# A decoder trunk on eight cores: two convolutions and one norm moved to other steps of the schedule

## What was changed

The input projection runs its 12 groups in another order (`IN_ORDER`): the groups of RG's input, then those of the short convolution, then the rest. The RG and short convolutions, which stood in the chain, stand beside the input projection. The chain's steps are shifted, RG's recurrence stands beside HG's states, and the down-projection half steps are spread by a list, `DN_AFTER`. The FFN's norm is a step "R" of its own, inserted behind the first of the four PG steps; it uses the bank `po[1]` and a buffer `rsF` of its own. For that, the gate projection's input moves from `hyF` to `hyP`, a part of `a_buf`.

```diff
+IN_ORDER = (0, 1, 2, 9, 10, 11, 3, 4, 5, 6, 7, 8)
-F_WEIGHTS = ([[]] + [[G_UP(j)] for j in range(FC)] + ...
+F_WEIGHTS = ([[G_UP(j)] for j in range(FC)] + ...
+DN_AFTER = (2, 3, 5, 6, 7, 8, 9, 9, 10, 10, 11, 12, 13, 13, 14, 15, 16, 17)
...
     if s < M_CHAIN:
-        return 1 + 22 * (s - 3) // 9
+        return F_DN * (s - 3) // 9
     if s < M_OUT:
-        return F_DN + 16 * (s - M_CHAIN + 1) // CHAIN
+        return F_DN + DN_AFTER[s - M_CHAIN]
...
+            if s == 0 and 0 < k <= NTL:
+                out.insert(len(out) - 3 if k > 1 else len(out), ("R", k - 1, 0))
...
+    rsF = sb("rsF", [128, TT], F32)
+    hyP = a_buf[:, 8:16, :]
+    EVICT = ((0, 1), (2,), (3, 4, 5), (18, 19), (20, 21), (), (6, 7), (8,), (9, 10, 11), (12, 13), (14, 15), (16, 17))
...
 # TensorE: the chain
-                if 4 <= s < 7:
-                    c = s - 4
-                    e.wait_ge(s_u16, 3 * t + c + 1)
+                if 3 <= s < 6:
+                    c = s - 3
+                    e.wait_ge(s_u16, t + 1)
...
-                if s == 7:
+                if s == 6:
                     e.wait_ge(s_kd, t + 1)
...
-                if 12 <= s < 15:
-                    c = s - 12
+                if s in (11, 12, 14):
+                    c = (11, 12, 14).index(s)
                     e.wait_ge(s_S, 3 * t + c + 1)
...
+        def norm_f(t):
+            e.wait_ge(s_y, 8 * t + 8)
+            for k in range(KC):
+                e.wait_ge(s_fsq, 8 * t + k + 1)
+                i_ = mm(po[1][:], onesD[:], sqF[k], k == 0, k == KC - 1)
+            i_.then_inc(s_frg, 1)
...
-                    i_ = mm(pst[:], wv[:, k, 128 * (n % 2):128 * (n % 2) + 128], hyF[:, k, :], k == 0, k == KC - 1)
+                    i_ = mm(pst[:], wv[:, k, 128 * (n % 2):128 * (n % 2) + 128], hyP[:, k, :], k == 0, k == KC - 1)
...
 # ScalarE
+        def norm_f(t):
+            e.wait_ge(s_frg, t + 1)
+            if t > 0:
+                e.wait_ge(s_hyF, 8 * t)
+            rstd(rsF[:], po[1], s_frs, 2 * t)
...
-            for c in range(3):
-                e.wait_ge(s_rgu, 3 * t + c + 1)
-                e.wait_ge(s_mg, MG * t + MG_IN + 24)
-                act(u16[:, c, :], blk(rU, c), AF.Copy).then_inc(s_u16, 1)
-                if c < 2:
-                    yield
+            e.wait_ge(s_rgu, 3 * t + 3)
+            e.wait_ge(s_mg, MG * t + MG_IN + 24)
+            act(flat(u16), rU[:], AF.Copy).then_inc(s_u16, 1)
...
             for k in range(KC):
                 e.wait_ge(s_xn, 8 * t + k + 1)
-                if t + 1 < NTL and k == 0:
-                    e.wait_ge(s_y, 8 * (t + 1) + 5)
-                act(hyF[:, k, :], x_res[:, k, tsl], AF.Copy).then_inc(s_hyP, 1)
+                e.wait_ge(s_fg, FG * t + FG_DN + 8)
+                act(hyP[:, k, :], x_res[:, k, tsl], AF.Copy).then_inc(s_hyP, 1)
...
 # VectorE: beside the input projection
+            for s, ns in enumerate(EVICT):
+                if s == 5:
+                    for c in range(2):
...
+                        tt(ccv[:, c, 2:TT + 2], uM[c][:], bm(at(22 + c))[:], ALU.mult).then_inc(s_ccv, 1)
+                if s in (6, 7):
+                    sc_conv(s - 6)
+                if s in (8, 9, 10):
+                    rg_conv(s - 8)
+                yield
 # VectorE: the chain
             for c in range(3):
-                rg_conv(c)
...
                 e.tensor_tensor_scan(out=blk(hG, c), data0=smask[:], data1=blk(hT, c), initial=0.0,
                                      op0=ALU.mult, op1=ALU.add).then_inc(s_G, 1)
-                yield
-            sc_conv(0)
+            yield
+            for c in range(3):
+                step(ts(blk(kk, c), blk(kk, c), dd[:, 12 + c:13 + c], dd[:, 9 + c:10 + c], ALU.mult, ALU.add))
...
-            for c in range(3):
-                step(ts(blk(kk, c), blk(kk, c), dd[:, 12 + c:13 + c], dd[:, 9 + c:10 + c], ALU.mult, ALU.add))
...
-            sc_conv(1)
...
+            hg_states(0)
+            yield
+            hg_states(1)
+            yield
             e.wait_ge(s_rgb, 2 * t + 2)
             step(tt(rI[:], rI[:], rA[:], ALU.mult))
...
             step(tt(rI[:], rI[:], rU[:], ALU.mult))
+            k_b = own
+            yield
+            hg_states(2)
```

More of the change, by code:

```diff
@@ L49 @@
 CHAIN = 18
-M_WEIGHTS = ([[]] + [[G_IN(g)] for g in range(12)] + [[]] * CHAIN
+IN_ORDER = (0, 1, 2, 9, 10, 11, 3, 4, 5, 6, 7, 8)
+M_WEIGHTS = ([[]] + [[G_IN(g)] for g in IN_ORDER] + [[]] * CHAIN
              + [[G_OUT(g)] for g in range(4)])
-F_WEIGHTS = ([[]] + [[G_UP(j)] for j in range(FC)] + [[G_DN(n, hf)] for n in range(KC) for hf in range(2)] + [[]]
+F_WEIGHTS = ([[G_UP(j)] for j in range(FC)] + [[G_DN(n, hf)] for n in range(KC) for hf in range(2)] + [[]]
              + [[G_PG(g)] for g in range(4)] + [[G_PP], [], [], []])
@@ L57 @@
 M_CHAIN, M_OUT = 13, 13 + CHAIN
-F_UP, F_DN, F_HYP, F_PG, F_PP = 1, 23, 39, 40, 44
+F_DN, F_PG, F_PP = 22, 39, 43
+DN_AFTER = (2, 3, 5, 6, 7, 8, 9, 9, 10, 10, 11, 12, 13, 13, 14, 15, 16, 17)
 def f_after(s):
@@ L104 @@
     0, 1, 25, 31, 34, 40, 44, 46, 49, 52, 60)
-FG_RMS, FG_UP, FG_DN, FG_PG, FG_PP, FG = 0, 1, 45, 53, 61, 69
+FG_UP, FG_DN, FG_PG, FG_PP, FG = 0, 44, 52, 60, 68
 def _build():
@@ L232, in _build @@
     s_fsq = sem("f_square")
+    s_frg = sem("f_norm_group")
     s_frs = sem("f_rstd")
@@ L270, in w_read @@
         if g < 12:
-            return s_mg, MG * t + MG_IN + 2 * g + 2
+            return s_mg, MG * t + MG_IN + 2 * IN_ORDER.index(g) + 2
         if g < 16:
@@ L280, in w_read, with at @@
         return s_fg, FG * t + FG_PP + 8
+    def at(n):
+        return MG_IN + 2 * IN_ORDER.index(n // 2) + n % 2
+    EVICT = ((0, 1), (2,), (3, 4, 5), (18, 19), (20, 21), (), (6, 7), (8,), (9, 10, 11), (12, 13), (14, 15), (16, 17))
+    EV_AT = {n: a + 1 for a, n in enumerate(n for ns in EVICT for n in ns)}
     def ev(t, n):
-        return 22 * t + n + 1
+        return 22 * t + EV_AT[n]
     def pe_program():
@@ L330, in stage_m @@
             e.wait_ge(s_hyM, 8 * t + 8)
[L331 to L337, removed]
-                        for k in range(KC):
[L339 to L345, removed]
-                    yield
+            for g in IN_ORDER:
+                wv = weights("M", t, G_IN(g))[:, 0:2048].rearrange("p (k n) -> p k n", k=8)
+                for n in (2 * g, 2 * g + 1):
+                    c0 = 128 * (n % 2)
+                    pst = bank_m(s_ccv, 2 * t + n - 21) if n >= 22 else bank_m(s_ev, ev(t, n))
+                    if 12 <= n < 15:
+                        for jb in range(4):
+                            for k in range(KC):
+                                i_ = mm(pst[:, 128 * jb:128 * jb + 128], hyM[:, k, 128 * jb:128 * jb + 128],
+                                        wv[:, k, c0:c0 + 128], k == 0, k == KC - 1)
+                    else:
+                        for k in range(KC):
+                            i_ = mm(pst[:], wv[:, k, c0:c0 + 128], hyM[:, k, :], k == 0, k == KC - 1)
+                    i_.then_inc(s_mg, 1)
+                yield
             for s in range(CHAIN):
-                if 4 <= s < 7:
-                    c = s - 4
-                    e.wait_ge(s_u16, 3 * t + c + 1)
+                if 3 <= s < 6:
+                    c = s - 3
+                    e.wait_ge(s_u16, t + 1)
                     e.wait_ge(s_wgt, 16 * (l + 1))
@@ L363, in stage_m @@
                         i_.then_inc(s_mg, 1)
-                if 9 <= s < 12:
-                    c = s - 9
+                if 8 <= s < 11:
+                    c = s - 8
                     for h in range(2):
@@ L369, in stage_m @@
                             e.wait_ge(s_y, 8 * (t - 1) + 2 + c + 1)
+                        if h == 0 and c == 1 and t > 0:
+                            e.wait_ge(s_frs, 2 * t)
                         for j in range(4):
@@ L374, in stage_m @@
                         i_.then_inc(s_poi, 1)
-                if 8 <= s < 11:
-                    c = s - 8
+                if 7 <= s < 10:
+                    c = s - 7
                     for h in range(2):
@@ L383, in stage_m @@
                         i_.then_inc(s_mg, 1)
-                if s == 11:
+                if s == 10:
                     e.wait_ge(s_kdT, 3 * t + 3)
@@ L396, in stage_m @@
                     i_.then_inc(s_pox, 1)
+                if s == 12:
+                    updates(t, (2,), 1)
                 if s == 13:
-                    updates(t, (2,), 1)
                     for c in range(2):
@@ L451, in updates, with stage_f @@
             i_.then_inc(s_mg, 1)
-        def stage_f(t):
-            pst = bank_f(s_frs, 2 * t + 1)
+        def norm_f(t):
+            e.wait_ge(s_y, 8 * t + 8)
             for k in range(KC):
                 e.wait_ge(s_fsq, 8 * t + k + 1)
-                i_ = mm(pst[:], onesD[:], sqF[k], k == 0, k == KC - 1)
-            i_.then_inc(s_fg, 1)
-            yield
+                i_ = mm(po[1][:], onesD[:], sqF[k], k == 0, k == KC - 1)
+            i_.then_inc(s_frg, 1)
```

(89 more changed lines are left out.)

## What the kernel has to compute

```python
for i in range(DEPTH):
    z = rmsnorm(x, norm_mix_gain[i]) @ w_in[i]              # 1024 -> 3072
    a_u, a_gate, b_q, b_f, b_v, b_g, c_b, c_c, c_v = split(z)   # 6 of width 384, 3 of width 256
    y_a = rglru_group(...)     # RG: causal width-4 conv of a_u, gates r and i from it, linear recurrence,
                               #     times gelu(a_gate), head norm
    y_b = hgrn2_group(...)     # HG: gated linear recurrence with outer-product state, chunks of 64,
                               #     head norm, times silu(b_g)
    y_c = shortconv_group(...) # SC: c_b * causal width-3 conv of (c_c * c_v), head norm
    x = x + concat(y_a, y_b, y_c) @ w_out[i]
    h = rmsnorm(x, norm_ffn_gain[i])
    g, u = split(causal_dwconv(h @ ffn_w_up[i], ffn_conv_w[i]))   # width 3, 2 x 2816 channels
    x = x + (silu(g) * u) @ ffn_w_down[i]
    x = x + sigmoid(x @ ple_w_gate[i]) * (p[i] @ ple_w_proj[i])
return rmsnorm(x, final_norm_gain)
```

## The kernel as it stood

| | |
|---|---|
| time, median of 3 runs | 2105.82 us |
| the profiled execution's own time | 2109.06 us |
| its span on the slowest core | 2108.0 us |
| TensorE (PE) busy | 1740.0 us, 83% |
| VectorE (DVE) busy | 1407.2 us, 67% |
| ScalarE (ACT) busy | 1078.0 us, 51% |
| chain that ended last | PE 59%, DVE 21%, issue 9%, ACT 7%, DMA 3% |

### One profiled run, no edit

How to read it: one execution, slowest core, us unless ns; L and a number is a source line. 1 busy time by engine, 2 the same in 40 slices (tenths; PEclk the granted TensorE clock), 3 DMA queues, 4 the chain that set the end, 5 groups by cost and what they waited for, 6 DMA issues and landing times.

```text
span 2108.0 us, 32948 instructions; the slowest of 8 cores (2075.1 to 2108.0 us)
## 1 busy us (share of the span) xinstructions
PE 1740.0 (83%) x9008; PEld 779.3 (37%) x9008; DVE 1407.2 (67%) x2367; ACT 1078.0 (51%) x2176; POOL 257.9 (12%) x486
## 2 busy tenths in 40 slices
PE   1747998889969897889969897889978889687796
PEld 0323443334434443334424353334333344332232
DVE  1273678657884788657885688647776578857743
ACT  2463545536545555546546555636555465444522
POOL 0100111111111111111101111111111111110010
PEclk9958888999989999999989999999989999898887
DMA  8805885789849895679849795789857889496775
GB/s 191 154 1 84 127 125 77 109 122 148 130 67 145 126 152 87 100 128 152 131 69 151 118 149 88 104 129 146 147 88 117 127 129 161 69 142 90 128 103 102
DMA packets 80066, 248.58 MB, mean 118 GB/s; under 512 B 8464, under 2 KB 11152, under 8 KB 79888
## 3 DMA queue, kind: packets, MB, share of 16 engines
q0 software_dynamic: 70432, 229.01, 72.2%
q1 hardware_dynamic: 9456, 17.44, 3.0%
HBM read 467.02 MB, written 8.39 MB: 226 GB/s over the span
## 4 chain that ended last, share of the span: by engine, by line
PE 59%; DVE 21%; issue 9%; ACT 7%; DMA 3%; DVEq 1%; SPq 0%; ACTq 0%; POOLq 0%
PE ps_accF L293 36%; PE ps_accM L293 21%; DVE sb_fbuf L795 9%; DVE sb_hyF L795 2%; ACT sb_fbuf L533 2%; DVE sb_rU L795 2%; DVE sb_fbuf L799 2%; DMA sb_wbf<-w 2%; ACT L533 2%; PE ps_po L293 2%; DVE sb_fbuf L885 1%; DMA sb_x_res<-x 1%; DVE sb_tmF L792 1%; ACT sb_hyF L533 1%; DVE sb_hyM L795 1%
## 5 line engine op out<-in xcount | busy, mean ns | idle before, releaser
L293 PE MATMUL ps_accF<-sb_hyF,sb_wbf 128*128 128x512 bf16 x3328 | 777.5, 394 | 70.5 <-DVE sb_hyF L795 45.5
L795 DVE SCALAR_TENSOR_TENSOR sb_fbuf<-sb_fbuf,sb_par 128x512 bf16<-128x512 bf16 x704 | 528.9, 751 | 74.8 <-DVE sb_fbuf L795 1.4
L293 PEld LDWEIGHTS ps_accF<-sb_hyF,sb_wbf 128*128 128x128 bf16 x3328 | 332.2, 101 | 503.4 <-issue 190.5
L1064 POOL DMA_DIRECT2D sb_wbf<-w x472 | 250.8, 533 | 1806.1 <-PE ps_accF L293 1296.3
L293 PE MATMUL ps_accM<-sb_hyM,sb_wbf 128*128 128x512 bf16 x1856 | 427.7, 387 | 17.7 <-DVE sb_hyM L795 16.0
L293 PE MATMUL ps_accF<-sb_a_buf,sb_wbf 128*128 128x512 bf16 x1408 | 359.3, 412 | 8.0 <-DVE sb_a_buf L792 4.5
L533 ACT ACTIVATE sb_fbuf<-ps_accF 128x512 bf16<-128x512 f32 x352 | 207.7, 590 | 194.6 <-PE ps_accF L293 193.4
L293 PEld LDWEIGHTS ps_accM<-sb_hyM,sb_wbf 128*128 128x128 bf16 x1856 | 183.9, 99 | 246.3 <-issue 51.8
L533 ACT ACTIVATE sb_fbuf<-sb_fbuf 128x512 bf16<-128x512 bf16 (+1 forms) x192 | 131.0, 682 | 175.3 <-DVE sb_fbuf L795 173.5
L293 PEld LDWEIGHTS ps_accF<-sb_a_buf,sb_wbf 128*128 128x128 bf16 x1408 | 143.2, 104 | 196.2 <-issue 85.0
L799 DVE TENSOR_SCALAR sb_fbuf<-sb_fbuf,sb_par 128x512 bf16<-128x512 bf16 x352 | 122.8, 349 | 106.4 <-ACT sb_fbuf L533 105.0
(11 more groups left out here) (123 smaller groups left out, 1356.8 us busy)
## 6 DMA issues: line engine op xcount, KB each, us to landing
sb_wbf<-w POOLq DMA_DIRECT2D x344, 512.0 KB, 7.5
sb_wbf<-w POOLq DMA_DIRECT2D x128, 352.0 KB, 6.3
out<-sb_x_res SPq DMA_DIRECT2D x32, 256.0 KB, 11.1
sb_x_res<-x SPq DMA_DIRECT2D x3, 2048.0 KB, 17.3
sb_x_res<-x SPq DMA_DIRECT2D x8, 256.0 KB, 24.1
sb_pT<-p POOLq DMA_DIRECT2D x8, 256.0 KB, 12.1
sb_wgt<-w_gates POOLq DMA_DIRECT2D x2, 192.0 KB, 7.3
sb_smask<-cst SPq DMA_DIRECT2D x1, 256.0 KB, 3.7
```

The costliest lines, as they stand in the source:

```text
L293: return e.matmul(out, lhsT, rhs, start=start, stop=stop, skip_group_check=skip)
L795: return e.scalar_tensor_tensor(out=out, in0=in0, scalar=scalar, in1=in1, op0=op0, op1=op1)
L1064: e.dma_start(out=wbf[sl][:, 0:n], in_=src).then_inc(s_wld[sl], 16)
```

## Expected

TensorE, with VectorE nearly full, was taken to bound the projections, and VectorE and ScalarE the chain. From 2106 us, minus 45 (norm), minus 72 (chain), plus 30 (VectorE) gave 2019, then 2015 with a fuller TensorE; range 1960 to 2075.

## On the chip

New time over old: 0.9648, so faster.

The changed kernel takes 0.9648 of the time of the kernel before (95% interval 0.962 to 0.9676), 3.5% less. The two executions that the ratio rests on took 2032.3 and 2032.7 us, where the forecast was 2015 in a range of 1960 to 2075. Its median of four, 2046.87 us, holds two more in which one die ran at a lower clock; the ratio leaves them out.

The account below looks back on a forecast made before the run.

Parts of the forecast that it names:

- 45 us from the norm: FFN's up-projection: its 45.5 us wait for the norm mostly goes once the norm is issued among the gate projections; 45 us.
- 72 from the chain: Chain before the gate matmuls: moving VectorE's convolutions in front of it takes out 9 us a tile, 72 over eight tiles.
- 30 lost on VectorE: Projections: 15 us of convolutions a tile barely fit VectorE's 16 us idle; charged 4 us a tile, 30 in all.
- 42 us net in the forecast: Moved convolutions: 9 us won in each of eight tiles' chains, 4 lost in each of seven beside the projections.
- The last 4 us of the forecast: Whole kernel: a few us more from the fuller TensorE, taking the sum from 2019 to 2015 us.
- The 84 us that the forecast took for the stretch: Projections: some 84 us of stretch a tile, with VectorE idle 2.87 of 15, so 16 us free in all.
- The way in which it could have ended slower: VectorE limits the projections, paying 15 us in seven tiles (+105); chain returns 30, norm 45: 2136 us; slower 0.07.

## Looking back

### Why the prediction was right, and which term was mis-sized

The forecast was 2015 us, faster by 4%: 45 us from the norm, 72 from the chain, 30 lost on VectorE. The time fell by 3.5%, 74 us. The mechanisms were the ones it gave: the norm's wait went, the chain got shorter, and VectorE charged for it. But two terms were off in opposite directions, so that the sum is nearer than its parts, which is luck: the norm gave 51 to 55 us, not 45, and all the rest, 42 us net in the forecast, gave 19 (with the norm alone put back the kernel took 0.991 of the time before). The loss on VectorE was over twice what was counted. The last 4 us of the forecast, for a fuller TensorE, were read from no row, and no run separates them.

**The main cause of the gain is the early norm.** With the norm alone put back to its old place, the ratio to the kernel before rose from 0.9648 to 0.991, 55 us; with the convolutions in the chain as well, the norm's place was worth 51. Moving the five convolutions was worth another 34 to 38 us, and the other edits (the new order of the input projection, the chain's new steps, the buffers) cost 15 by themselves.

**The norm, forecast 45 us, measured 51 to 55.** The wait for `hyF` went as said; its 45.5 us hold 8.8 in the last FFN, which runs with no mixer beside it. On top came the slower matmuls behind it (a stretch at a mean clock of 0.84 before, at 1.00 after), about 2 us a tile, which the forecast named and didn't add: with the convolutions in the chain, moving the norm took 4.1 us out of the way to the up-projection and 2.2 out of the up-projection itself (107.6 to 105.4 us). In the last FFN, TensorE's timeline of the kernel before (core 3) shows 12.25 us from the norm's first matmul to the up-projection with only the norm's own matmuls in between:

```profile
1874.70 2.72 PE L293 MATMUL ps_accF<-sb_fbuf,sb_onesD 128*128 128x512 bf16 x6 [0.91 <-DVE sb_tmF L792]
1877.21 0.88 PE L293 MATMUL ps_accF<-sb_kk,sb_onesD 128*128 128x512 bf16 x2
1886.95 9.27 PE L293 MATMUL ps_accF<-sb_hyF,sb_wbf 128*128 128x512 bf16 x32 [8.86 <-DVE sb_hyF L795]
```

**The chain, forecast 9 us in each of eight tiles, was about right.** It fell from 73.6 to 65.7 us in a tile beside an FFN (64.8 on a core with no wait for weights), and the first tile, which has no FFN beside it, from 132.6 to 122.1. The gates' wait fell from 95.4 to 10.2 us, but that is not the measure of it: with the convolutions put back into the chain while its new steps stayed, the gates waited only 17.1 us, and the chain took 78.0 us, more than before, since a down-projection step then waited 12.33 us for a bank that VectorE had not yet emptied. So the new steps without the move are a loss; whether the move without the new steps would have gained as much was not run.

**The mis-sized term is the cost on VectorE.** The forecast read 2.87 us idle of 15 in VectorE's row as 16 us free for the 15 us of convolutions, and charged 4 us a tile. The up-projection went from 107.8 to 116.5 us, 8.7 us a tile (7.5 on a core with no wait for weights, where it took 115.3). The early norm shortens the same stretch, so the convolutions' own price is higher: with the early norm kept and the convolutions put back into the chain the stretch took 105.4 us, and with the norm at its old place 107.6 without and 117.5 with the moved convolutions. Either way that is 9.9 us a tile, 69 in seven tiles, where 30 were counted. It uses up what the chain wins: with the norm at its old place a steady tile took 239.0 us with the convolutions moved and 239.1 in the kernel before.

The idle time was read as free time. (The 84 us that the forecast took for the stretch are in no row either; it is 107.8 us long, and 84.70 is VectorE's busy time in it.) It is not free: where VectorE in the changed kernel goes from one instruction to the next with no wait, it is marked busy for 6.17 of 7 us, 0.88 (TensorE is busy throughout in these 7 us too; the rows after these show VectorE alone at its limit):

```profile
990.00:997.00 7.00, 7.00 (x34) 3.17 (x33) 6.17 (x11) 2.87 (x9) 1.06 (x2) 1.00 0.94 162
```

So 12.13 of 15 was 13.8 of 15 in terms of a full engine, and 84 us of it had 7 us to give, not 16; the whole stretch had 9. The Trainium skill (Perfetto Trace Analysis, Identifying the Most-Contended Engine) calls occupancy a fair measure, for the Vector engine, of how close it is to its limit. Here the limit is reached at 0.88, so the measurement decides: the share must be compared with that of a stretch where the engine is known to be full.

The kernel before had such a stretch. In its last FFN no mixer runs beside the up-projection. VectorE is marked busy for 17.65 of 20 us there, 0.88 again, with no wait, while TensorE waits; TensorE's timeline shows VectorE's pace, one step of 16 matmuls each 4.48 us, of which TensorE works 3.61:

```profile
1920.00:1940.00 20.00, 16.30 (x74) 6.79 (x74) 17.65 (x32) 10.46 (x33) 2.66 (x5) 1.00 0.84 125
...
1924.81 3.61 PE L293 MATMUL ps_accF<-sb_hyF,sb_wbf 128*128 128x512 bf16 x16 [0.87 <-ACT sb_fbuf L533]
1929.29 3.61 PE L293 MATMUL ps_accF<-sb_hyF,sb_wbf 128*128 128x512 bf16 x16 [0.87 <-ACT sb_fbuf L533]
```

22 steps of 4.48 are 98.6 us. With 1.3 for the product of the short convolution's inputs that is 100 of the 108 us of the stretch before: 8 us free, and 5 of the 105.4 that the stretch takes with the early norm. In the kernel after, each RG convolution holds VectorE for 3.02 us, from its first instruction to the start of the next work (960.88 to 963.90), and each short one for 2.97 (944.46 to 947.43); three and two of them are 15.0 us. The sum, 114.9, is an estimate of VectorE's need; measured 115.3. With about 12 us of this work left out (a first tap takes 0.45 us and a gate's product 0.60 where the convolutions took 3.02 and 2.97), the stretch fell to 105.7 us and the whole kernel to 0.9326 of the time before, which shows that it is VectorE's work and not the new order of the groups that lengthens the stretch.

**The way in which it could have ended slower** was that VectorE becomes the limit of the projections and pays all 15 us a tile, while the chain returns only 30 us in all. The first half came true in part: of the 15 us, 10 were paid. The chain returned 8 to 9 us a tile against the kernel before, not 30 in all.

A first reading of the two traces held that the moved convolutions are worth nothing in the steady state: 8 us won in the chain, 9 lost beside the projections. Against the kernel before that holds for the move and the new steps together (239.1 and 239.0 us a tile). But the new steps cost by themselves, 3.4 us a tile and 15 us in all, so the move alone, within the kernel with the new steps, is worth 3.3 us a steady tile and 34 to 38 us in all. A tile's stages before and after hold all edits at once and can't tell the two apart.

### What to carry to other kernels

Moving work from a stretch where one engine waits into one where another engine is full pays only as far as the engine that does it has real time there; measure that against a stretch of the same trace in which it runs flat out, not against 100%. A norm that a projection waits for is worth its own step in the schedule, among matmuls that don't need it, with a bank and a buffer of its own. When an edit has several parts, run the corners: parts that look like trimming can cost by themselves, as the new steps did here (15 us). The Trainium skill (Perfetto Trace Analysis, Optimization Strategy) says that regimes with different limits may gain from being interleaved. The trace agrees only in part: moving the convolutions out of the chain took 8 to 9 us from it in each tile against the kernel before, and the bill in the fuller regime was 10; what was left came mostly from the first tile, where the projections had nothing beside them.

### What the runs showed of the hardware that was not expected

In this trace, VectorE instructions that wait for the one before are further apart than independent ones of the same size. In the kernel after, eight independent SCALAR_TENSOR_TENSOR of the FFN's norm take 5.39 us, and two taps of a convolution, of which the second waits for the first, take 1.61:

```profile
865.76 5.39 DVE L815 SCALAR_TENSOR_TENSOR sb_hyF<-sb_x_res,sb_par,sb_rsF 128x512 bf16<-128x512 f32 x8 [1.15 <-ACT sb_rsF L555]
```

At a mean of about 0.75 us each, that is (5.39 - 0.75) / 7 = 0.66 us from start to start in the one case and 1.61 - 0.75 = 0.86 in the other. The Trainium skill (VectorE: DVE Perf Modes, The DRAIN you can't avoid) reports a chain of copies in which semaphores between them cost nothing extra; for these instructions the trace shows 0.2 us. The two cases differ in their types too (inputs in float32 and in bf16), and the part of the semaphore is not separated from that of the dependence. Whether taps of two convolutions, taken in turn, would close the gap was not tried.

In the second tile the slowest core had a granted clock of about 0.8 on average (between the levels of 1.2 and 2.4 GHz) through the whole up-projection, in both kernels, though TensorE was busy throughout (the first row is the kernel before, core 7; the second, from the kernel after, core 3):

```profile
201.30:328.60 127.30, 127.30 (x553) 56.16 (x554) 86.58 (x150) 63.71 (x166) 15.34 (x29) 0.80 0.75 116
```

```profile
181.70:307.60 125.90, 125.90 (x553) 55.86 (x552) 99.67 (x170) 65.50 (x169) 15.86 (x30) 0.81 0.73 122
```

Other cores of the same executions (3 and 0) took 108.2 and 114.7 us for it, at 0.98 and 0.99. So the low clock cost 19 us before and 11 after: in the kernel after VectorE sets the pace at full clock, and a slower TensorE costs less. It struck cores 6 and 7 in the one execution and 2 and 3 in the other. On the cores without it the longest span went from 2087.1 to 2017.4 us, a ratio of 0.967, so the gain of 3.5% is not made by this stretch. What sets it off stays open.
